# Attention's distances as rows of the score product, more heads scored ahead, and the second inverses turned later

## The edit

The distance term is put into the score product. Nine of the 64 zero partitions of each head's key plane are filled: eight rows say which block of 128 keys a column belongs to, one holds its place in the block. The queries get a buffer of their own for two rows of units, `qs` [128, 2, 8, 128], in which each head has its 64 channels and nine rows made of slopes. `qs` shares its memory with the index stage's `kiT`. The rows of keys and the first two rows of queries are prepared in the index stage; the later ones by GpSimd and the queue during attention. VectorE's operation now gives the negated sum and its minimum. The weights have four slots instead of two, and the scores are made three units ahead (two from row 4 on). The gate is scaled and turned one unit earlier. In the odd layer, the turn and the store of the second batch of inverses move from tiles 14 and 15 to tiles 20 and 19.

```diff
@@ phase_index: queue, GpSimd
+            sp.wait_ge(zeroed, 4)
+            for h in range(2):
+                for n in range(H // 2):
+                    sp.dma_start(kz[extra_rows(h), 2 * n + h], g["c_ak"]).then_inc(pos_in, 16)
...
+            sp.wait_ge(blank, 2)
+            for i in range(2):
+                for h in range(2):
+                    sp.dma_start(SIDE(qs[extra_rows(h), i], h), SIDE(g["c_aq"][:, i], h)).then_inc(slope_in, 16)
...
+                nc.gpsimd.memset(qs[:].rearrange("p a (c o) t -> p (a c) o t", o=2)[own_rows(1 - h), :, h], 0.0).then_inc(blank, 1)
...
+                    nc.gpsimd.tensor_copy(SIDE(qs[own_rows(h), i], h), qT[own_rows(h), :, i * P:(i + 1) * P]).then_inc(turned_q, 1)
@@ phase_attend: queue
-            sp.dma_start(dist, g["c_dist"]).then_inc(c_in, 16)
+            def load_slopes(i):
+                sp.wait_ge(qk, (i - 1) * H)
+                for h in range(2):
+                    sp.dma_start(SIDE(qs[extra_rows(h), i % 2], h), SIDE(g["c_aq"][:, i], h)).then_inc(slope_in[i % 2], 16)
@@ phase_attend: GpSimd
-            for u, (i, h) in enumerate(units):
...
-                nc.gpsimd.tensor_tensor(bias[:, u % 2, 0:n], alibi[:, u % 2, 0:n], score[:, OFF[i]:OFF[i] + n], ALU.add).then_inc(bias_d, 1)
+            for i in range(2, NT):
+                pool.wait_ge(qk, (i - 1) * H)
+                for h in range(2):
+                    nc.gpsimd.tensor_copy(SIDE(qs[own_rows(h), i % 2], h), qT[own_rows(h), :, i * P:(i + 1) * P]).then_inc(turned_q, 1)
@@ phase_attend: TensorE
+        wide = lambda u: units[u][0] >= 4
+        banks = lambda u: (2 * (u % 2), 2 * (u % 2) + 1) if wide(u) else (u % RING_S,)
+        scored_at = lambda u: u - (2 if wide(u) else 3)
+        scored_in = {k: [u for u in range(U) if scored_at(u) == k] for k in range(-3, U)}
+        steps = range(-3, U)
...
-                    last = nc.tensor.matmul(ps_s[u % 2][:, s0:s0 + w], qT[:, h // 2, i * P:(i + 1) * P], kz[:, h, s0:s0 + w],
-                                            start=True, stop=True)
-                last.then_inc(qk, 1)
-                if u >= 1:
-                    turn_weights(u - 1)
-                if h == 3 and i:
+            for k in steps:
+                for u in scored_in[k]:
+                    score_unit(u)      # matmul of qs[:, i % 2, h] with kz[:, h, s0:s0 + w]
+                if k < 0:
+                    continue
+                turn_weights(k)
+                i, h = units[k]
+                if h == 2 and i:
                     turn_gate(i - 1)
@@ phase_attend: ScalarE
-                nc.scalar.activation(alibi[:, u % 2, 0:n], dist[:, lo:lo + n], ACT.Copy, scale=-2.0 ** (-8.0 * (h + 1) / H)).then_inc(alibi_d, 1)
...
+                    nc.scalar.activation(s[:, u % RING_S, 0:n], s[:, u % RING_S, 0:n], ACT.Exp, bias=nmx[:, u:u + 1], scale=-1.0,
+                                         accum_out=den[:, u:u + 1]).then_inc(exped, 1)
@@ phase_attend: VectorE
-                nc.vector.tensor_tensor_reduce(s[:, u % 2, 0:n], ps_s[u % 2][:, 0:n], bias[:, u % 2, 0:n], 1.0, -HUGE,
-                                               ALU.add, ALU.max, mx[:, u:u + 1]).then_inc(summed, 1)
-                dve.wait_ge(summed, u + 1)
-                nc.vector.tensor_scalar(nmx[:, u:u + 1], mx[:, u:u + 1], -1.0, None, ALU.mult).then_inc(nmx_d, 1)
-                if u:
-                    copies(u - 1)
+                    nc.vector.tensor_tensor_reduce(s[:, u % RING_S, 0:n], ps_s[:, b[0]:b[-1] + 1].rearrange("p b n -> p (b n)")[:, 0:n],
+                                                   score[:, OFF[i]:OFF[i] + n], -1.0, HUGE, ALU.add, ALU.min, nmx[:, u:u + 1]).then_inc(summed, 1)
...
+                copies(k)
@@ odd layer: queue, ScalarE
-                if i == 15:
+                if i == NVG + 1:
                     store_inverse(1)
...
-                if i == 14:
+                if i == NVG + 2:
                     turned(1)
```

More of the change, by code:

```diff
@@ L379, in index_rows, with own_rows, extra_rows, phase_index @@
     return x_tail[:].rearrange("p (t n) -> p t n", t=NT)
-def phase_index(nc, g, xT, qT, kz, score, score_s, ident, w, x_tail, room):
+AROWS = NT + 1
+SIDE = lambda ap, h: ap.rearrange("p (c o) t -> p c o t", o=2)[:, :, h]
+def own_rows(h):
+    return slice(h * HD, (h + 1) * HD)
+def extra_rows(h):
+    return slice((1 - h) * HD, (1 - h) * HD + AROWS)
+def phase_index(nc, g, xT, qT, kz, qs, score, score_s, ident, w, x_tail, room):
     with ExitStack() as c:
@@ L393, in phase_index @@
         qiT = sb("ix_qiT", [P, 4, T])
-        kiT = sb("ix_kiT", [P, 2, T])
+        kiT = qs[:].rearrange("p a h t -> p a (h t)")
         rel = sb("ix_rel", [P, 4, AW])
@@ L431, in phase_index @@
         zeroed = sem("ix_zeroed")
+        blank, turned_q, pos_in, slope_in = sem("ix_blank"), sem("ix_turned_q"), sem("ix_pos_in"), sem("ix_slope_in")
         sig_d, silu_d, v_out, k_out = sem("ix_sig_d"), sem("ix_silu_d"), sem("ix_v_out"), sem("ix_k_out")
@@ L474, in _ @@
             sp.wait_ge(v_out, 32)
+            sp.wait_ge(pos_in, 16 * H)
+            sp.wait_ge(slope_in, 64)
             for i in range(4):
@@ L492, in _ @@
             nc.gpsimd.memset(ones, 1.0).then_inc(ones_done, 1)
+            pool.wait_ge(ones_done, 1)
+            pool.wait_ge(pe_done, n1 + len(units))
+            for h in range(2):
+                nc.gpsimd.memset(qs[:].rearrange("p a (c o) t -> p (a c) o t", o=2)[own_rows(1 - h), :, h], 0.0).then_inc(blank, 1)
+                pool.wait_ge(blank, h + 1)
+            pool.wait_ge(act_done, n1 + len(units) + 8)
+            for i in range(2):
+                for h in range(2):
+                    nc.gpsimd.tensor_copy(SIDE(qs[own_rows(h), i], h), qT[own_rows(h), :, i * P:(i + 1) * P]).then_inc(turned_q, 1)
+                    pool.wait_ge(turned_q, 2 * i + h + 1)
             for q, n in enumerate(gates):
@@ L678, in __init__, with phase_attend @@
         self.uvg, self.w = sb("uvg", [P, RING, 3 * AW]), sb("w", [P, KD, D])
-def phase_attend(nc, g, qT, kz, score, go, room):
+RING_S = 4
+def phase_attend(nc, g, qT, kz, qs, score, go, room):
     with ExitStack() as c:
@@ L688, in phase_attend @@
         v = room[:, 0:NT * AW].rearrange("p (t n) -> p t n", t=NT)
[L689 to L692, removed]
+        s = sb("at_s", [P, RING_S, T])
         pT = sb("at_pT", [P, SLOTS, AW])
-        mx = sb("at_mx", [P, NT * H])
         nmx = sb("at_nmx", [P, NT * H])
@@ L699, in phase_attend @@
         gT = sb("at_gT", [P, AW])
-        ps_s = [c.enter_context(nc.psum_tensor(f"at_pss{i}", [P, T], F32)) for i in range(2)]
+        ps_s = c.enter_context(nc.psum_tensor("at_pss", [P, RING_S, AW], F32))
         ps_t = [c.enter_context(nc.psum_tensor(f"at_pst{i}", [P, AW], F32)) for i in range(2)]
@@ L703, in phase_attend @@
         v_in = sem("at_v_in")
-        c_in, ga_in = sem("at_c_in"), [sem(f"at_ga_in{i}") for i in range(2)]
-        qk, summed, nmx_d, exped, alibi_d, bias_d = (sem(f"at_{n}") for n in ("qk", "summed", "nmx", "exped", "alibi", "bias"))
+        slope_in, ga_in = ([sem(f"at_{n}{i}") for i in range(2)] for n in ("slope_in", "ga_in"))
+        turned_q, qk, summed, exped = (sem(f"at_{n}") for n in ("turned_q", "qk", "summed", "exped"))
         tr, ev, pv, link_v, gated = (sem(f"at_{n}") for n in ("tr", "ev", "pv", "link", "gated"))
@@ L709, in phase_attend @@
         units = [(i, h) for i in range(NT) for h in range(H)]
+        U = len(units)
         tg = [(u, k0, min(4, i + 1 - k0)) for u, (i, h) in enumerate(units) for k0 in range(0, i + 1, 4)]
@@ L717, in phase_attend, with bank_user @@
         gate_place = {i: last_tg[(i + 1) * H + 2] + i + 1 if i < NT - 1 else len(tg) + i for i in range(NT)}
+        wide = lambda u: units[u][0] >= 4
[3 more added lines that the diff above has]
+        steps = range(-3, U)
+        def bank_user(u):
+            return max((x for x in range(u) if set(banks(x)) & set(banks(u))), default=-1)
         block = c.enter_context(nc.Block())
@@ L741, in _ @@
                 sp.dma_start(ga[:, i % 2], h_d[i * P:(i + 1) * P, COL_GA:COL_GA + AW]).then_inc(ga_in[i % 2], 16)
+                if i >= 1 and i + 1 < NT:
+                    load_slopes(i + 1)
                 if i >= 1:
@@ L749, in _ @@
         def _(pool):
-            for u, (i, h) in enumerate(units):
[L751 to L754, removed]
-                nc.gpsimd.tensor_tensor(bias[:, u % 2, 0:n], alibi[:, u % 2, 0:n], score[:, OFF[i]:OFF[i] + n], ALU.add).then_inc(bias_d, 1)
+            for i in range(2, NT):
+                pool.wait_ge(qk, (i - 1) * H)
+                for h in range(2):
+                    nc.gpsimd.tensor_copy(SIDE(qs[own_rows(h), i % 2], h), qT[own_rows(h), :, i * P:(i + 1) * P]).then_inc(turned_q, 1)
+                    pool.wait_ge(turned_q, 2 * (i - 2) + h + 1)
         @block.tensor
@@ L769, in slot_free, with score_unit @@
                     pe.wait_ge(ev, group_at[at - 2] + 1)
+            def score_unit(u):
```

(80 more changed lines are left out.)

## The program it belongs to

```python
def sparse_attend(q, k_sel, v_sel, pos_sel, qpos, slopes):
    s = jnp.einsum('bthd,btkhd->bhtk', q, k_sel) * (HEAD_DIM ** -0.5)
    dist = (qpos[None, :, None] - pos_sel).astype(F32)
    s = s - slopes[None, :, None, None] * dist[:, None]
    s = jnp.where(valid[:, None], s, -jnp.inf)      # valid: pos_sel <= qpos
    p = jax.nn.softmax(s, axis=-1)
    o = jnp.einsum('bhtk,btkhd->bthd', p, v_sel)
...
slopes = 2 ** (-8 * (arange(8) + 1) / 8)
```

## Baseline

| | |
|---|---|
| median of 3 runs | 1967.96 us (1965.73 to 1975.79) |
| the profiled execution's own time | 1974.72 us |
| span of the profile | 1972.5 us |
| TensorE busy (matmul) | 1743.0 us, 88% |
| VectorE, ScalarE, GpSimd busy | 62%, 30%, 20% |
| mean granted TensorE clock | 0.935 |
| attention's value and score products | 575.45 to 761 us of the span |

### Profiler output for the unedited kernel

The page is one execution under the profiler, slowest core; times in us unless marked ns, Lnnn a source line. Parts: engine busy times, 40 slices in busy tenths (PEclk is TensorE's granted clock), DMA queues, the critical chain, the costliest instruction groups (busy, mean ns, idle before and its releaser), DMA issues. The chain is left out here.

```text
span 1972.5 us, 30606 instructions
## 1 busy us (share of the span) xinstructions
PE 1743.0 (88%) x11692; PEld 993.6 (50%) x11692; DVE 1227.7 (62%) x2302; ACT 587.7 (30%) x1179; POOL 402.7 (20%) x386
## 2 busy tenths in 40 slices
PE   8999899999978888997689999998799777775967
PEld 4644554444435555442456666644344466663432
DVE  2034589988926666765786676758734346572388
ACT  0000570001125552111765545542121133341100
POOL 0101200001224552110013333210034303233030
PEclk9999999999989999998789999999899888886989
DMA  8414511230122204320554444543557486847402
GB/s 284 120 44 131 198 62 67 80 123 33 38 91 65 97 29 156 113 71 34 102 197 135 135 128 137 170 127 70 133 172 204 112 204 164 204 103 220 147 22 87
DMA packets 272046, 237.09 MB, mean 120 GB/s; under 512 B 131116, under 2 KB 227756, under 8 KB 271644
## 3 DMA queue, kind: packets, MB, share of 16 engines
q1 hardware_dynamic: 268644, 226.18, 39.4%
q0 software_dynamic: 3264, 9.02, 1.2%
HBM read 155.15 MB, written 84.53 MB: 122 GB/s over the span
## 5 line engine op out<-in xcount | busy, mean ns | idle before, releaser
L634 DVE TENSOR_SCALAR_CACHE_REDUCE ix_flags<-low,ix_cand 128x384 bf16<-128x384 f32 (+1 forms) x186 | 163.7, 942 | 12.2 <-DVE ix_cand L651 12.0
L276 PE MATMUL ei_ps<-ev_w,ev_xT 128*128 128x512 f32 x384 | 167.7, 599 | 4.0 <-DMA ev_w<-in_e_w_in 4.0
L551 PE MATMUL ix_ps<-ev_w,ev_xT 128*128 128x512 f32 x384 | 165.6, 593 | 0.0
L1955 PE MATMUL ri_ps<-od_w,low 128*128 128x512 f32 x256 | 116.8, 616 | 8.3 <-ACT od_big L2159 5.8
L276 PEld LDWEIGHTS ei_ps<-ev_w,ev_xT 128*128 128x128 f32 x384 | 73.5, 192 | 96.1 <-issue 96.0
L551 PEld LDWEIGHTS ix_ps<-ev_w,ev_xT 128*128 128x128 f32 x384 | 72.7, 190 | 91.0 <-issue 91.0
L1930 PE MATMUL ri_ps<-low,od_w 128*128 128x384 f32 (+1 forms) x384 | 116.8, 457 | 0.3 <-DVE low L2253 0.3
L1930 PE MATMUL ri_ps<-ri_xm,od_w 128*128 128x384 f32 (+1 forms) x384 | 115.0, 453 | 0.0
L1955 PE MATMUL ri_ps<-od_w,ri_xm 128*128 128x512 f32 x256 | 113.6, 598 | 0.0
L551 PE MATMUL ix_ps<-low,ev_xT 128*128 128x512 f32 x256 | 110.3, 592 | 0.0
L755 POOL TENSOR_TENSOR at_bias<-at_alibi,low 128x128 f32<-128x128 f32 (+7 forms) x64 | 89.9, 1410 | 91.2 <-ACT at_alibi L834 88.2
(11 more groups left out here) (378 smaller groups left out, 3268.6 us busy)
## 6 DMA issues: line engine op xcount, KB each, us to landing
ev_w<-in_e_w_in SPq DMA_DIRECT2D x6, 2048.0 KB, 10.7
scratch_h<-ix_qiT SPq DMA_DIRECT2D x40, 256.0 KB
kz<-in_x_prompt SPq DMA_DIRECT2D x16, 512.0 KB, 4.7
od_w<-in_c_w_in SPq DMA_DIRECT2D x16, 512.0 KB
od_w<-in_c_w_in SPq DMA_DIRECT2D x4, 2048.0 KB, 9.1
scratch_h<-ei_stage POOLq DMA_DIRECT2D x24, 256.0 KB, 2.3
ev_w<-scratch_h SPq DMA_DIRECT2D x3, 2048.0 KB, 18.9
go_uvg<-scratch_h SPq DMA_DIRECT2D x8, 768.0 KB, 5.4
```

What stands on the lines that cost most here:

```text
L276: last = nc.tensor.matmul(ps[n % NB][0:rows(t), 0:cw], xT[:, kd, t * P:t * P + rows(t)], rhs, start=(kd == 0), stop=(kd == KD - 1))
L551: last = nc.tensor.matmul(ps[n % NB][:], xT[:, kd, t * P:(t + 1) * P], w_rest[s][:, kd], start=(kd == 0), stop=(kd == KD - 1))
L634: link(nc.vector.tensor_scalar(flags[:, at:at + x.shape[1]], x, s, 0.0, op, ALU.add, accum_out=cnt[:, j:j + 1]), wait=j == NTOP - 1)
L1955: last = nc.tensor.matmul(out[:], xm[j][:, kd, t * P:(t + 1) * P], w[:, a, kd], start=(kd == 0), stop=(kd == KD - 1))
```

## Timing with the edit

New time over old: 0.977, so faster.

| | before | after |
|---|---|---|
| median | 1967.85 us (4 runs, 1965.73 to 1975.79) | 1924.06 us (4 runs, 1918.64 to 1931.23) |
| ratio to before, 95% interval | | 0.977 (0.9741 to 0.9798), faster |
| span of the profile | 1972.5 us | 1916.8 us |
| mean granted TensorE clock | 0.935 | 0.955 |

The change takes 44 us off by the medians, 40 to 51 us by the interval; 29 us were forecast. The profiled execution of before took 1974.72 us, near the top of its runs, and the one after, 1918.64 us, is the fastest of its own, so the two spans lie further apart (55.7 us) than the medians do.

A forecast was written before the change was run, and what follows sets the result against it. The prediction took TensorE to bound the kernel in both changed places: 16 us from attention plus 13 us from the second inverses, 29 us off 1967.96, gave about 1939 us, range 1927 to 1950.

The forecast's parts named there:

- TensorE's own work stays, so only its idle time can be won: Attention: TensorE works back to back in the last rows, so its work stays and only waits can go; 16 us.
- the sum of shown waits: Attention: waits counted as gone plus the earlier start, 13 + 1.5 + 3.5 = 18 us, taken as 16 for possible overlap.
- The exponential's waits go because the scores are made ahead and the chain is shorter: Attention: scoring two or three heads ahead with a shorter chain removes 13 of 17.9 us of waits for exponentials.
- Without the distance table the values land 2 us sooner: Attention's start: values no longer load behind the table, landing about 2 us sooner; 3.5 us together with three more scored heads.
- three more heads are scored by then: Attention's start: three more heads scored before the first value product; 3.5 us together with the earlier values.
- The gate turn keeps a wait: Attention: the gate turn still follows a VectorE copy, so only 1.5 of its 6.6 us goes.
- The 13.3 us ahead of the corner products pass to the end: Second inverses: turned six projection tiles later, TensorE's wait for ScalarE's corner copy goes; 13 us reach the end.
- The feared wait for the next weights: Second inverses: the 13.3 us become a wait for weights; with attention's waits only changing names, about 1963 us.
- Preparing queries, slopes and positions costs nothing: Preparation before attention: it falls under projections that keep TensorE full; 0 us.

## Afterwards

### Why the prediction was right in its places and too small in its sizes

The main cause of the outcome: TensorE stopped pausing in attention, and with that it lost not only 17 us of idle time but also 8.5 to 12.7 us of busy time, which took attention's stage (from its first score product to the next stage's first turn) from 184 to 188 us down to 159 us. In the odd layer it lost a single wait of 13 us ahead of a corner product, the step that joins the small inverses. Timed alone, attention's change takes 30.4 us off (ratio 0.9846) and the later turn of the inverses 17.6 us (ratio 0.9911); the whole took 44 us off. The prediction gave 16 and 13 us and said 1939 us, in a range of 1927 to 1950, for 1924 us. Direction and places were right; both terms were too small, and attention's carries most of the miss.

**TensorE's own work stays, so only its idle time can be won: this step failed.** The prediction counted pauses that the trace names and held the busy time constant. Windows of attention's stage: the kernel before, then the kernel with only the inverses moved (its attention is the same), then the kernel after.

```profile
575.45:763.76 188.31, 158.77 (x1088) 103.57 (x1089) 114.33 (x312) 97.52 (x201) 89.95 (x66) 0.91 0.19 67
```

```profile
575.70:760.10 184.40, 154.56 (x1089) 100.90 (x1090) 114.35 (x312) 97.43 (x201) 90.00 (x66) 0.94 0.20 68
```

```profile
576.26:735.10 158.84, 146.11 (x1089) 101.14 (x1089) 104.50 (x248) 60.83 (x137) 7.40 (x14) 0.95 0.23 77
```

The second figure is the stage's length, the third TensorE's busy time. Idle time went from 29.5 and 29.8 us to 12.7 us, 17 us less, which is what the sum of shown waits had promised (16 to 18 us). That the idle time fits is partly luck, since its parts missed and cancelled: all 17.9 us of waits for exponentials went and not 13, those of the gate turn fell by 2.2 us and not 1.5, and the wait for the values, counted with the start as 3.5 us to be won, grew by 2.9 us. (The first exponential's 4.5 us are among the 17.9 and lie at the start as well.) But the same 1089 matmuls also took 8.5 to 12.7 us less busy time. Two things lie in that.

First, a pause costs more than the trace shows for it. Two heads of the row with 768 keys, timeline of TensorE (start, us, engine, line, operation), in the kernel with only the inverses moved:

```profile
677.24 1.56 PE L811 MATMUL at_pss<-kz,qT 128*128 128x512 f32 x4
678.63 0.82 PE L777 MATMUL at_pst<-ident,at_s 128*128 128x128 f32 x6
679.28 1.46 PE L811 MATMUL at_pss<-kz,qT 128*128 128x512 f32 x4
681.10 0.87 PE L777 MATMUL at_pst<-ident,at_s 128*128 128x128 f32 x6 [0.36 <-ACT at_s L848]
681.90 1.53 PE L800 MATMUL at_pso<-at_pT,low 128*64 128x128 f32 x24
683.37 0.70 PE L811 MATMUL at_pss<-kz,qT 128*128 128x512 f32 x1
```

and in the kernel after:

```profile
663.26 1.56 PE L831 MATMUL at_pss<-kz,qs 128*128 128x512 f32 x4
664.66 0.82 PE L840 MATMUL at_pst<-ident,at_s 128*128 128x128 f32 x6
665.31 1.46 PE L831 MATMUL at_pss<-kz,qs 128*128 128x512 f32 x4
666.60 0.82 PE L840 MATMUL at_pst<-ident,at_s 128*128 128x128 f32 x6
667.35 1.53 PE L863 MATMUL at_pso<-at_pT,low 128*64 128x128 f32 x24
668.81 0.70 PE L831 MATMUL at_pss<-kz,qs 128*128 128x512 f32 x1
```

The two heads took 6.13 us (677.24 to 683.37) and take 5.55 us (663.26 to 668.81). The wait that is gone was shown as 0.36 us, and 0.58 us were won. Where nothing waits, the turn starts about 0.16 us before the score product's interval ends (664.66 against 663.26 + 1.56); the wait takes that overlap away as well. (The profile models the ends of matmuls; the 0.58 us come from starts alone.) The Trainium skill describes this overlap in "TensorE: Matmul & The Clock Gate", Part 2, "Step-by-step: what each phase is for": one matmul's drain is covered by the next one's fill, and an isolated one can't hide it. The two timelines agree in kind: 0.22 us over the shown wait. In the rows of blocks 2 to 7 (384 to 1024 keys) the old attention showed 24 waits of TensorE for exponentials, and after there are none; at 0.2 us each that is an estimate of 5 us.

Second, the clock. Between 575 and 763 us of the span of before, the granted clock was at its half level (1.2 GHz) until 601.3 us, and again for 3.4 us from 652.5 and for 3.4 us from 707.1 us. Windows of before around the last of these (the third figure is TensorE's busy time, the third from the end the granted clock):

```profile
704.00:706.00 2.00, 0.98 (x7) 0.75 (x7) 1.93 (x7) 0.96 (x3) 0.97 (x1) 1.00 0.00 0
706.00:708.00 2.00, 1.18 (x8) 0.89 (x10) 1.14 (x3) 1.50 (x3) 1.12 (x1) 0.79 0.03 8
708.00:710.00 2.00, 2.00 (x24) 2.00 (x22) 0.00 (x0) 1.07 (x2) 0.85 (x1) 0.50 0.00 0
```

Just before it fell, TensorE had waited 1.67 us for the gate's copy. After, that wait is 1.1 us and the clock stays at 1.0 from 592 us to the stage's end. In the kernel with only the inverses moved, whose attention is the old one, the clock was back at 594.4 us already and fell once, so this part differs between executions: 33 and 22 us at the half level against 16 us after. At most half of the difference, 3 to 8.5 us, is lost time. Clock and overlap together cover the 8.5 to 12.7 us; the split between them is worked out, not measured apart. One more kernel bears the overlap out: with everything changed but the scores made one unit ahead, the clock was back at 595.4 us and did not fall while attention's matmuls ran, and TensorE was busy for 151.7 us, 5.6 us more than after. The clock explains at most half of the 3.4 us by which it came back later, 1.7 us, so about 4 us are left for the pauses.

**The exponential's waits go because the scores are made ahead and the chain is shorter: right, but the two partly replace each other.** The short chain is the one without GpSimd's sum, ScalarE's multiply and VectorE's negation; a unit is one head of one block of 128 queries. With both, attention's stage takes 158.6 us. With the short chain and scores one unit ahead it takes 169.6 us; with the old chain and scores two or three units ahead 166.3 us; with neither 184 to 188 us. Apart, the two take 15 to 19 and 18 to 22 us off, together 26 to 30. About half of the short chain's gain is the folded negation (VectorE's operation gives the negated sum at once): that alone gives 177.8 us.

| distances made by | negation | scores ahead | stage |
|---|---|---|---|
| ScalarE and GpSimd | own instruction | 1 | 188.3 and 184.4 us |
| ScalarE and GpSimd | folded | 1 | 177.8 us |
| score product | folded | 1 | 169.6 us |
| ScalarE and GpSimd | own instruction | 2 or 3 | 166.3 us |
| ScalarE and GpSimd | folded | 2 or 3 | 161.5 us |
| score product | folded | 2 or 3 | 158.6 and 158.8 us |

The last four rows also have four slots for the weights instead of two, and each stage is from one trace. The most conspicuous part of the change, the distance term as rows of the score product, freed GpSimd of 90 us and ScalarE of 43 us of work (and gave GpSimd 7 us of copies) and is worth some 3 us of the stage once the scores are ahead, less than the 3.9 us between the two traces of the first row. The timing does not tell the kernel with folded negation and look-ahead alone (ratio 0.9845, 0.9799 to 0.9892) from the whole attention change (0.9846, 0.9804 to 0.9887).

**Without the distance table the values land 2 us sooner: wrong.** The first value product, which waits for them, starts at 585.93 us before and 585.66 us after, although their load now stands first in its queue. The load was issued 0.4 us later, and from issue to use it was 10.1 us and is 9.4 us. TensorE waits 5.2 us for them instead of 2.3 us. That three more heads are scored by then was right: seven instead of four, in 9.4 us from the first score product instead of 10.5 us. From there on the stage gained further, because TensorE no longer paused for exponentials and the clock returned earlier.

**The gate turn keeps a wait: right.** 6.6 us became 4.4 us. In the order of TensorE's turns the gate's place did not move. That VectorE has less to do before the copy is the likely reason, not tested by itself; with the negation folded alone the wait was 5.7 us.

**The 13.3 us ahead of the corner products pass to the end: right, and 2 to 4 us short.** With the turn of the inverses at its old tile ScalarE sat in front of unfinished inverses, with its copy for a corner product queued behind, and TensorE waited 13.3 us in the kernel before and 13.9 us with attention's change alone. The stretch from the first corner product to the first g tile fell from 27.6 and 29.2 us to 12.3 us, 15.3 to 16.9 us less. The rest over the wait is mostly the clock again, at its half level until 1427.3 us in the kernel before: behind the wait the corner product took 1.92 instead of 1.20 us and the v tile of the sample rows 3.08 or 3.64 instead of 1.95 us. The feared wait for the next weights did not come: the g tiles start without one.

**Preparing queries, slopes and positions costs nothing: right as far as the traces show.** Attention's first score product starts at 576.26 us after and at 575.45 us before; with attention's change alone it starts at 575.6 us.

### What to carry to other kernels

When the bounding engine is TensorE, count a wait at its shown length plus what overlaps when nothing waits, and ask what the granted clock does behind it; here a sum of shown waits was 17 us and the gain 26 to 30 us. Before moving work off the other engines, try to start the product earlier in TensorE's order and to shorten the chain by a cheap fold: here these two gave all but some 3 us of the stage's gain, with GpSimd and ScalarE as loaded as before. A long copy that waits for another engine belongs where its input is long done, since everything behind it in that queue waits too.

### What the runs showed of the hardware that was not expected

The granted clock fell in the midst of attention although TensorE paused at most 1.7 us at a time there (the waits before 652.5 and 706.8 us were 1.57 and 1.67 us, with shorter pauses around them); behind the equal waits that ended at 678.88 and 739.55 us it did not fall. And after the wait for the values it stayed at the half level for 15 us (585.9 to 601.3 us) while TensorE was busy for most of the time: 12.7 of the 14 us from 586 to 600. The Trainium skill describes this kind of case, of another kernel, in "TensorE: Matmul & The Clock Gate", "A second HAM failure mode: psum-queue depth-cycling": frequent short pauses between groups of matmuls let the clock swing between both levels. The trace of before agrees. That of after agrees too: with the same matmuls and, behind the values, six pauses of at most 1.15 us in place of those, it has the clock back 6.3 us behind the first value product and no fall until the stage's end. Which of the pauses count is not shown: with the negation folded alone, 23 waits for exponentials were left (the longest, 4.6 us, ahead of the values) and gate waits of up to 1.5 us, and once back at 597.3 us the clock did not fall before the stage's end either.
